# Banded attention in a hybrid attention block: scores that alternate between row halves, value products turned into column halves

**Profile.** How to read it: one execution, slowest core, us unless ns; L and a number is a source line. 1 busy time by engine, 2 the same in 40 slices (tenths; PEclk the granted TensorE clock), 3 DMA queues, 4 the chain that set the end, 5 groups by cost and what they waited for, 6 DMA issues and landing times.

```text
span 540.0 us, 8533 instructions; the slowest of 8 cores (532.3 to 540.0 us)
## 1 busy us (share of the span) xinstructions
PE 519.8 (96%) x2579; PEld 429.1 (79%) x2579; DVE 309.5 (57%) x495; ACT 267.2 (49%) x489; POOL 80.5 (15%) x113
## 2 busy tenths in 40 slices
PE   5998999999999999999899999989999999999995
PEld 5886888888888888887587888868888888888884
DVE  3688757544543442255877786847556574458414
ACT  4768335652551222223677766746628356157421
POOL 1025332331221122100012222100000000000001
PEclk8899899999999999999999999989999999999999
DMA  7978325344211111100200087819777676666712
GB/s 215 303 194 299 136 85 166 115 129 120 85 45 44 45 44 45 63 26 8 70 1 2 1 225 247 232 42 300 208 195 182 185 189 183 193 164 190 193 40 78
DMA packets 36613, 71.43 MB, mean 132 GB/s; under 512 B 4181, under 2 KB 7765, under 8 KB 36570
## 3 DMA queue, kind: packets, MB, share of 16 engines
q1 hardware_dynamic: 36570, 70.89, 45.0%
HBM read 69.83 MB, written 1.05 MB: 131 GB/s over the span
## 4 chain that ended last, share of the span: by engine, by line
PE 84%; DVE 5%; DMA 4%; issue 3%; ACT 2%; SPq 1%; DVEq 0%; POOLq 0%; ACTq 0%; POOL 0%
PE ps L1370 24%; PE ps L1372 23%; PE ps L1371 23%; PE ps L1538 3%; PE ps L1511 3%; DMA ring_raw<-w_gu 2%; PE ps L1415 1%; PE ps L1522 1%; DVE wkv_lo L993 1%; PE ps L1476 1%; DMA xt_raw<-xt 1%; DMA wkv_raw<-w_vd 1%; PE ps L1453 1%; DVE probs_b L1133 1%; PE ps L1509 1%
## 5 line engine op out<-in xcount | busy, mean ns | idle before, releaser
L1370 PE MATMUL ps<-wkv_hi,xt_hi 128*128 128x512 f32 x256 | 103.2, 403 | 2.2 <-DVE wkv_lo L993 2.2
L1372 PE MATMUL ps<-wkv_hi,xt_lo 128*128 128x512 f32 x256 | 100.4, 392 | 0.0
L1371 PE MATMUL ps<-wkv_lo,xt_hi 128*128 128x512 f32 x256 | 100.0, 391 | 0.0
L1159 DVE SCALAR_TENSOR_TENSOR ring_lo<-ring_raw,columns,ring_hi 128x512 fp32r<-128x512 f32 x96 | 66.5, 749 | 14.8 <-ACT ring_hi L792 14.7
L1370 PE MATMUL ps<-ring_hi,h_hi 128*128 128x512 f32 x176 | 69.4, 394 | 1.9 <-DVE ring_lo L1159 1.9
L1055 DVE TENSOR_TENSOR keys<-ps,keys 64x512 fp32r<-64x512 f32 x32 | 22.1, 690 | 83.9 <-ACT keys L715 83.7
L1372 PE MATMUL ps<-ring_hi,h_lo 128*128 128x512 f32 x176 | 69.0, 392 | 0.0
L792 ACT ACTIVATE ring_hi<-ring_raw,columns 128x512 fp32r<-128x512 f32 x96 | 62.7, 723 | 12.5 <-DMA ring_raw<-w_gu 11.6
L1371 PE MATMUL ps<-ring_lo,h_hi 128*128 128x512 f32 x176 | 68.8, 391 | 0.0
L1370 PEld LDWEIGHTS ps<-wkv_hi,xt_hi 128*128 128x128 f32 x256 | 48.2, 188 | 13.0 <-issue 3.6
L1372 PEld LDWEIGHTS ps<-wkv_hi,xt_lo 128*128 128x128 f32 x256 | 48.2, 188 | 10.5
(11 more groups left out here) (167 smaller groups left out, 885.9 us busy)
## 6 DMA issues: line engine op xcount, KB each, us to landing
ring_raw<-w_gu SPq DMA_DIRECT2D x88, 256.0 KB, 3.7
ring_raw<-w_down SPq DMA_DIRECT2D x44, 256.0 KB, 3.8
xn_sb<-xn SPq DMA_DIRECT2D x17, 512.0 KB, 5.4
xt_raw<-xt SPq DMA_DIRECT2D x14, 512.0 KB, 3.3
ring_raw<-w_out SPq DMA_DIRECT2D x12, 256.0 KB, 8.2
own_raw<-w_dq SPq DMA_DIRECT2D x8, 256.0 KB, 8.0
own_raw<-w_qa SPq DMA_DIRECT2D x8, 256.0 KB, 8.4
wkv_raw<-w_kd SPq DMA_DIRECT2D x8, 256.0 KB, 5.5
```

Source lines behind the costliest of these rows:

```text
L1159: dve.scalar_tensor_tensor(lo, raw, gain, hi.bitcast(F32), ALU.mult, ALU.subtract).then_inc(tail_split, 1)
L1370: pe.matmul(to, a_hi, b_hi, start=first, stop=False)
L1371: pe.matmul(to, a_hi, b_lo, start=False, stop=False)
L1372: return pe.matmul(to, a_lo, b_hi, start=False, stop=last)
```

**Old kernel.**

| what | value |
|---|---|
| median of three runs | 541.5 us (540.18 to 541.6) |
| profiled execution, its own time | 541.52 us |
| profiled execution, span of the slowest core | 540.0 us (the others 532.3 to 539.1) |
| TensorE matmuls busy | 519.8 us, 96% of the span |
| TensorE weight loads busy | 429.1 us, 79% |
| VectorE / ScalarE / GpSimd busy | 309.5 / 267.2 / 80.5 us |
| chain that ended last, TensorE's share | 84% |

**Computes.**

```python
def swa_sink_attention(q, k, v, sinks):
    b, s, hq, d = q.shape
    nc = s // CHUNK
    qb = q.reshape(b, nc, CHUNK, SWA_KV_HEADS, SWA_GROUP, d)

    def band(t):
        tc = t.reshape(b, nc, CHUNK, SWA_KV_HEADS, d)
        pad = jnp.pad(tc, ((0, 0), (SWA_WIN_CHUNKS - 1, 0), (0, 0), (0, 0), (0, 0)))
        return jnp.concatenate([pad[:, i:i + nc] for i in range(SWA_WIN_CHUNKS)], axis=2)

    kb, vb = band(k), band(v)
    scores = jnp.einsum('bncugd,bnmud->bnugcm', qb, kb).astype(jnp.float32) * (HEAD_DIM ** -0.5)
    slot_chunk = jnp.arange(SWA_WIN_CHUNKS * CHUNK) // CHUNK
    key_chunk = jnp.arange(nc)[:, None] - (SWA_WIN_CHUNKS - 1) + slot_chunk[None, :]
    valid = key_chunk >= 0
    scores = jnp.where(valid[None, :, None, None, None, :], scores, NEG)
    sink = sinks.astype(jnp.float32).reshape(SWA_KV_HEADS, SWA_GROUP)[None, None, :, :, None, None]
    sink = jnp.broadcast_to(sink, scores.shape[:-1] + (1,))
    p = jax.nn.softmax(jnp.concatenate([scores, sink], axis=-1), axis=-1)[..., :-1]
    out = jnp.einsum('bnugcm,bnmud->bncugd', p.astype(v.dtype), vb)
    return out.reshape(b, s, hq * d)
...
def reference(...):
    ...
        h = rms_norm(x, norm_mix_pre[l])
        proj = h @ w_in[l]
        ...
        out_a = swa_sink_attention(qa, ka, va, swa_sinks[l])
        ...
        out_b = diff_attention(qd, kd, vd, lam, diff_subln[l], lambda_init)
        mixed = jnp.concatenate([out_a, out_b], axis=-1) @ w_out[l]
        x = x + rms_norm(mixed, norm_mix_post[l])
        h = rms_norm(x, norm_ffn_pre[l])
        f = (jax.nn.silu(h @ w_gate[l]) * (h @ w_up[l])) @ w_down[l]
        x = x + rms_norm(f, norm_ffn_post[l])
```

**Patch.** The scores of two head pairs, one in each row half, are issued together and alternate between the halves; both are marked as done at their last matmul. The row sums are inverted ahead of the turning, in a step of their own ("norm"), and VectorE multiplies the probabilities by them. The turned probabilities are laid out with four heads side by side, so that the value product takes the values (64 columns of a key/value head) as its weights and 512 columns of probabilities as the moving side; the two key/value heads write the two halves of the output's rows (the array's column halves). The output comes out turned, so `mix_turn` and its waits go; it is copied as it is and split from there. The rows of `w_out` are reordered on the host to fit.

```diff
@@ -234,7 +234,7 @@
     halo_lo = sb("halo_lo", [P, KC, P], 126 * KB, F32R)
     halo_raw = sb("halo_raw", [P, KC, P], 126 * KB)
     swa_probs = sb("swa_probs", [P, SH, 2 * P], 102 * KB)
-    swa_pt = sb("swa_pt", [P, GROUP, 4, P], 110 * KB)
+    swa_pt = sb("swa_pt", [P, 2, 2, GROUP, P], 110 * KB)
     swa_kt = sb("swa_kt", [P, 3, P], 118 * KB)
     swa_v = sb("swa_v", [P, 3, P], 119.5 * KB)
     swa_mask = sb("swa_mask_sb", [P, 2, 2 * P], 122 * KB)
@@ -734,7 +734,6 @@
                 if s == 1 and g == 0:
 
                     act.wait_ge(swa_turned, GROUP)
-                    act.wait_ge(swa_o_read, 1)
                 for e in range(2):
                     h = swa_heads(g)[1] + e
                     last = act.activation(swa_probs[:, h, :], ps[:, swa_bank(s, g), e * 2 * P:(e + 1) * 2 * P], ACT.Exp,
@@ -747,12 +746,15 @@
                 act.wait_ge(swa_turned, GROUP * s + g + 1)
                 if s == 1 and g == 0:
                     act.wait_ge(swa_attended, 1)
-                act.activation(swa_pt[:, g], ps[:, swa_bank(s, GROUP + g), :].rearrange("p (a n) -> p a n", n=P), ACT.Copy)\
+                u, j = g % 2, g // 2 * 2
+                act.activation(swa_pt[:, u, :, j:j + 2, :].rearrange("p n e q -> p e n q"),
+                               ps[:, swa_bank(s, GROUP + g), :].rearrange("p (e n q) -> p e n q", e=2, n=2), ACT.Copy)\
                     .then_inc(swa_read, 1)
 
             def mix_hi_of(s):
-                act.wait_ge(mix_turned, s + 1)
-                act.activation(mix_hi[:, s, 0:4, :], ps[:, TURN_BANK, :].rearrange("p (a n) -> p a n", n=P), ACT.Copy)\
+                act.wait_ge(v_projected, TILES - 1 + s)
+                act.wait_ge(swa_o_read, s + 1)
+                act.activation(mix_hi[:, s, 0:4, :], swa_out[:, s, :].rearrange("p (a n) -> p a n", n=P), ACT.Copy)\
                     .then_inc(mix_hi_done, 1)
 
             def exp_unit(k, unit, m, half_):
@@ -1080,19 +1082,24 @@
                 dve.tensor_tensor(swa_gap[:, of], sink[:, of], swa_top[:, of], ALU.subtract)
                 dve.tensor_scalar(swa_bias[:, of], swa_top[:, of], -1.0, None, ALU.mult).then_inc(swa_bias_ready, 1)
 
-            def swa_out_of(s):
+            def swa_norm_of(s):
                 dve.wait_ge(swa_read, 2 * GROUP * s + GROUP)
                 dve.wait_ge(swa_gap_done, s + 1)
                 swa_wait(dve.tensor_tensor(swa_sums[:, :], swa_sums[:, :], swa_gap[:, :], ALU.add))
                 swa_wait(dve.reciprocal(swa_recip[:, :], swa_sums[:, :]))
+                for g in range(GROUP):
+                    of = slice(swa_heads(g)[1], swa_heads(g)[1] + 2)
+                    dve.tensor_tensor(swa_probs[:, of, :], swa_probs[:, of, :],
+                                      swa_recip[:, of].unsqueeze(2).broadcast_to([P, 2, 2 * P]), ALU.mult)\
+                        .then_inc(swa_normed, 1)
+
+            def swa_out_of(s):
                 dve.wait_ge(swa_attended, s + 1)
-                dve.tensor_tensor(swa_out[:, s, :].rearrange("p (h d) -> p h d", d=HD),
-                                  ps[:, swa_bank(s, 2 * GROUP), :].rearrange("p (h d) -> p h d", d=HD),
-                                  swa_recip[:, :].unsqueeze(2).broadcast_to([P, SH, HD]), ALU.mult).then_inc(swa_o_read, 1)
+                dve.tensor_copy(swa_out[:, s, :], ps[:, swa_bank(s, 2 * GROUP), :]).then_inc(swa_o_read, 1)
 
             def mix_lo_of(s):
                 dve.wait_ge(mix_hi_done, s + 1)
-                dve.tensor_tensor(mix_lo[:, s, 0:4, :], ps[:, TURN_BANK, :].rearrange("p (a n) -> p a n", n=P),
+                dve.tensor_tensor(mix_lo[:, s, 0:4, :], swa_out[:, s, :].rearrange("p (a n) -> p a n", n=P),
                                   mix_hi[:, s, 0:4, :].bitcast(F32), ALU.subtract).then_inc(mix_split, 1)
 
             def top_of(k, unit, m, half_):
...
@@ -1262,6 +1269,8 @@
                 for what, s, g in swa_steps(i, 0):
                     if what == "scores":
                         swa_top_of(s, g)
+                    elif what == "norm":
+                        swa_norm_of(s)
                     elif what == "out":
                         swa_out_of(s)
                 if i == 1:
...
@@ -1440,23 +1451,27 @@
                 if end == KC:
                     last.then_inc((k_projected, v_projected)[v], 1)
 
-            def swa_score(s, g):
-                if s == 0 and g == 0:
+            def swa_scores(s, first):
+
+                if s == 0 and first == 0:
                     pe.wait_ge(turned_read, JOBS_BEFORE)
                     pe.wait_ge(swa_v_done, 3)
                     pe.wait_ge(rope_parted, JOBS_BEFORE)
-                swa_free(pe, s, g)
-                u, h = swa_heads(g)
-                rows = slice(u * HD, (u + 1) * HD)
+                swa_free(pe, s, first)
+                swa_free(pe, s, first + 1)
                 for e in range(2):
                     for n, tile in enumerate((2, s)):
-                        last = pe.matmul(ps[:, swa_bank(s, g), (2 * e + n) * P:(2 * e + n + 1) * P],
-                                         swa_qt[rows, h % GROUP + e, s, :],
-                                         swa_kt[rows, tile, :], start=True, stop=True)
-                last.then_inc(swa_scored, 1)
+                        for g in (first, first + 1):
+                            u, h = swa_heads(g)
+                            rows = slice(u * HD, (u + 1) * HD)
+                            last = pe.matmul(ps[:, swa_bank(s, g), (2 * e + n) * P:(2 * e + n + 1) * P],
+                                             swa_qt[rows, h % GROUP + e, s, :],
+                                             swa_kt[rows, tile, :], start=True, stop=True)
+                            if e == 1 and n == 1:
+                                last.then_inc(swa_scored, 1)
 
             def swa_turn(s, g):
-                pe.wait_ge(swa_read, 2 * GROUP * s + GROUP)
+                pe.wait_ge(swa_normed, GROUP * s + g + 1)
                 swa_free(pe, s, GROUP + g)
                 for e in range(2):
                     for n in range(2):
@@ -1468,34 +1483,21 @@
             def swa_attend(s):
                 pe.wait_ge(swa_read, 2 * GROUP * (s + 1))
                 swa_free(pe, s, 2 * GROUP)
-                for g in range(GROUP):
-                    u, first = swa_heads(g)
-                    for e in range(2):
-                        h = first + e
-                        for n, tile in enumerate((2, s)):
-                            last = pe.matmul(ps[:, swa_bank(s, 2 * GROUP), h * HD:(h + 1) * HD], swa_pt[:, g, 2 * e + n, :],
-                                             swa_v[:, tile, u * HD:(u + 1) * HD], start=(n == 0), stop=(n == 1))
+                for n, tile in enumerate((2, s)):
+                    for u in range(2):
+                        of = slice(u * HD, (u + 1) * HD)
+                        last = pe.matmul(ps[of, swa_bank(s, 2 * GROUP), :], swa_v[:, tile, of],
+                                         swa_pt[:, u, n, :, :].rearrange("p h q -> p (h q)"), start=(n == 0), stop=(n == 1))
                 last.then_inc(swa_attended, 1)
 
             def swa(i, part):
                 for what, s, g in swa_steps(i, part):
-                    if what == "scores":
-                        swa_score(s, g)
+                    if what == "scores" and g % 2 == 0:
+                        swa_scores(s, g)
                     elif what == "turns":
                         swa_turn(s, g)
-                    else:
+                    elif what == "out":
                         swa_attend(s)
-
-            def mix_turn(s):
-
-                pe.wait_ge(swa_o_read, s + 1)
-                if s == 0:
-                    pe.wait_ge(turned_read, JOBS_BEFORE + TILES)
-                else:
-                    pe.wait_ge(mix_split, 1)
-                for a in range(4):
-                    last = pe.transpose(ps[:, TURN_BANK, a * P:(a + 1) * P], swa_out[:, s, a * P:(a + 1) * P], ident[:, :])
-                last.then_inc(mix_turned, 1)
 
             def score(k, unit, m, half_):
                 s, head = slot_of(k), k // 2
@@ -1514,9 +1516,7 @@
 
             def turn_a(k, group, tile):
                 pe.wait_ge(combined, [piece for piece, first, end in pieces_of(k) if first <= tile * P < end][0] + 1)
-                if group == 0:
-                    pe.wait_ge(mix_split, 2)
-                else:
+                if group >= 1:
                     pe.wait_ge(a_copied, group)
                 for a in range(4):
                     last = pe.transpose(ps[:, TURN_BANK, a * P:(a + 1) * P],
@@ -1681,10 +1681,8 @@
             pe.wait_ge(v_copied, last + 1)
             pe.wait_ge(turned_read, JOBS_BEFORE + TILES)
             score(0, *first[1])
-            mix_turn(0)
             project(end, 1, KC // 2, KC)
             score(0, *first[3])
-            mix_turn(1)
             score(1, *second[0])
             score(1, *second[1])
```

(13 more changed lines are left out.)

**Outcome.** The kernel now needs 1.1% less time.

The changed kernel takes 535.24 us where the kernel before takes 540.84 us (medians of four runs each; the fourth run of the kernel before took 539.78 us): 5.6 us less, and a ratio of 0.9888 with a 95% interval of 0.9855 to 0.9921. The profiled execution took 533.67 us, with a span of 532.1 us on the slowest core.

The account below looks back on a forecast made before the run. The prediction took TensorE to bound the kernel where the change acts. It summed 2.6 + 2.6 + 0.1 + 0.4 to some 5.5 us saved (about 0.5 without overlap) and forecast 536.5 us, range 533.5 to 541.0.

Parts of the forecast that it names:

- That TensorE bounds the stretch: In the stretch holding most of the banded attention, TensorE is busy 41.00 of 41.00 us, VectorE only 23.23.
- The scores: Four banded score blocks of 16 matmuls: six more hidden matmuls a block save 0.64 us each block, 2.6 us in all.
- The value products: Banded value products, two slots: three changes of column half each hide one record, 1.3 us a slot, 2.6 in all.
- new shape: Value products as 8 records of 512 columns: 3.4 us one by one against 3.48, no gain; 0.1 in the sum.
- The one-per-change rule: Scores and value products: each change from one array half to the other hides one matmul, 0.107 us in the scores.
- The turning back: Turning the banded output back goes: two blocks, about 0.4 us each, the second worth nothing before an idle; 0.4 us.
- The division of the probabilities: Eight added VectorE multiplies, 2.8 us per slot, counted as nothing: VectorE has 17.8 us free, turns come a projection later.
- The way to slower: Scores and products: nothing overlaps, 24 and 6 more half switches cost 0.1 us each, 3 us, giving 544 us; slower 0.05.

**Why the prediction was right, and which of its terms were off.**

The forecast was 536.5 us, 5.0 us under the 541.5 us known for the kernel before; measured were 535.24 us, 5.6 us under the 540.84 us of that kernel. The mechanism was the one named, but the rule by which its size was reckoned was wrong.

The main cause of the 5.6 us: in both parts of the change two halves of TensorE's array work at the same time, in a stretch in which TensorE is busy without a gap. The scores had used the halves mostly one after the other; the value products had used the whole array with 64 moving columns each, at 3.48 us a slot, about what they cost in one half alone. With the scores grouped by row half again and the value products put into one column half, and all else of the change kept, the kernel took 540.09 us: 4.85 of the 5.6 us went (by the ratios to the kernel before, 0.9976 for 0.9888, 4.8 of 6.1 us). The stretch from the first banded scores to the end of the last banded products was then 81.28 us long, where the changed kernel has 75.67 and the kernel before 80.92: in it the whole gain went.

**That TensorE bounds the stretch** was right. From the first banded scores to the end of the last banded products it is busy 80.92 of 80.92 us before and 75.66 of 75.67 us after, and the stretch shrank by what the blocks shrank, 5.25 us.

**The scores** were to gain 2.6 us, from overlap already seen in the trace before. The overlap was there, and the gain was 2.1 us on TensorE; with the scores grouped again, a block went from 1.09 back to 1.64 us and the kernel took 537.01 us instead of 535.24. The step that failed is the rule behind the size: each change from one half to the other was to hide one record. The prediction's own figures said otherwise: the sixteenth record of a block starts 1.44 us after the first, while fifteen distances of its 0.107 to 0.113 us are 1.6 to 1.7 us, so more than one place was already missing. The timeline of the kernel before, cut off 0.54 and 0.59 us after a block's start, shows what happens instead:

```profile
84.06 0.71 PE L1453 MATMUL ps<-swa_kt,swa_qt 64*128 64x128 f32 x4
```

```profile
84.06 0.93 PE L1453 MATMUL ps<-swa_kt,swa_qt 64*128 64x128 f32 x6
```

Four records have begun by 84.60 and six by 84.65. As records of one half stand 0.11 us apart, the sixth is the first of the other half: that half starts when the first half has three of its eight records left. Three overlapped, so the block had 8 + 8 - 3 = 13 places in time. Alternating, it has 8. Five places at 0.11 us are 0.55 us, which is what a block lost (1.64 - 1.09). The prediction had counted six, from one hidden record to seven; it went from three to eight.

**The value products** were to gain 2.6 us, and 0.1 from their new shape. They gained 2 x (3.48 - 1.86) = 3.2 us. The same rule failed: it counted three hidden records of eight, one for each change of half; in fact all four of one half run beside the four of the other. With both heads' products in one column half the same eight records cost 3.57 us instead of 1.86 and the kernel took 538.43 us. The estimate of 0.43 us for a record of 512 columns held, and the new shape alone is worth nothing (3.57 us against 3.48). It matters because it lets the two heads lie in different column halves. The one-per-change rule was also tried directly: with the four records of one half ahead of the four of the other, a single change instead of three, the products still cost 1.88 us.

**The turning back** was to be worth 0.4 us and is worth 0.1. With the eight transposes put back, the stretch up to the first turning of the differential attention was 97.31 us against 97.20 without them. The prediction had seen that the second four stand ahead of an idle of TensorE, but took the first four as whole gain. There too the end is set by the exponentials of ScalarE and the division on VectorE: TensorE lost 0.70 us of work in that stretch and the stretch 0.11 us. Without the transposes TensorE waits 0.29 us for the exponentials at a place where it did not wait before, and 1.65 us instead of 1.22 us at the next.

**The division of the probabilities** was to cost nothing, and cost no time of TensorE. But the reason given, that the turns come a projection later, leaves less room than it seems. VectorE can't begin before the last term of the row sums has come from ScalarE. In the changed kernel:

```profile
100.18 0.17 DVE L1088 TENSOR_TENSOR swa_sums<-swa_sums,swa_gap 128x8 f32<-128x8 f32 x1 [1.59 <-ACT swa_gap L743]
...
100.75 2.51 DVE L1092 TENSOR_TENSOR swa_probs<-swa_probs,swa_recip 128x512 f32<-128x512 f32 x4
...
102.37 1.02 PEld L1479 LDWEIGHTS ps<-ident,swa_probs 128*128 128x128 f32 x8
102.59 1.03 PE L1479 MATMUL ps<-ident,swa_probs 128*128 128x128 f32 x8
```

A multiply lasts 0.69 us and they follow each other 0.61 us apart, so the second, which the first eight transposes need, ends near 102.05. That is 0.3 us ahead of the weight load at 102.37. In slot 1 the multiplies begin at 141.61 and the loads at 143.03, which leaves 0.1 us by the same count. So the division is free by 0.3 us in slot 0 and by 0.1 us in slot 1. That it is free was read from the trace alone; no run left it out.

**The way to slower**, a cost of 0.1 us for each switch between halves, doesn't occur: the products cost 1.86 us with three switches in a block and 1.88 us with one.

The measured sum is 2.1 + 3.2 + 0.1 = 5.4 us. The prediction said some 5.5, but its four terms (2.6, 2.6, 0.1 and 0.4) add up to 5.7. That the sum came out so near is luck in part: a score term 0.5 us too large and a turning term 0.3 us too large met a product term 0.5 us too small.

The Trainium skill, page "TensorE: Matmul & The Clock Gate", Part 3 (Packing small matmuls), says that matmuls in different row or column groups of the array run together, so that a pack lasts as long as one matmul plus about 4 ns for each further one. The trace agrees: two value products of 0.64 us each fit into 0.65 us in the changed kernel. An estimate for the products of a slot by that rule is four pairs at the 0.43 us between records, 1.7 us, beside the 1.86 measured.

**What to carry to other kernels.**

Matmuls that use half of the array's rows or columns are worth pairing with ones of the other half, where TensorE is busy without a gap: the pair then costs what one costs. Strict alternation isn't needed for blocks of four records a half, but with eight a half the second half started late, with three of the first left (1.64 us for a block instead of 1.09); count places in time, not changes of half. Work taken off TensorE shortly ahead of one of its waits is given back in that wait, so look at what ends the wait before you count it.

**What the runs showed of the hardware.**

- TensorE's matmuls of the two halves don't start in program order. With the value products grouped by half, the fifth of the program started beside the first; with the scores grouped, the ninth started as the sixth. So the words on the kernel before, that every engine works through its instructions in program order, don't hold for TensorE's starts across the halves. The Trainium skill, page "TensorE: Matmul & The Clock Gate", Part 3, calls the starts of matmuls strictly first in, first out in program order. Here the measurement decides: across the two halves of the array they aren't. Whether the order holds within a half can't be told from records that look alike.
- How far TensorE looks past a busy half has a limit: the second half of a score block, eight records a half, began only when three records of the first had not started. With the value products grouped, four records a half, it began at once, and there too three of the first had not started. Whether that limit counts records, weight loads or both wasn't tried.
- Records of fp32 matmuls with 64 columns of weights and 512 moving columns stand 0.43 us apart in one column half. Two halves together get through them nearly twice as fast: the same eight records took 3.57 us in one half and 1.86 us in both.
